# Turning activation tiles by transposing DMAs instead of TensorE, with the norm weights applied token-major

**Trace summary.** One profiled execution on the slowest core, in us unless ns is written; L12 is line 12 of the kernel. 1 busy time (PEld: TensorE's weight loads), 2 busy tenths in 40 slices (PEclk: granted clock), 3 DMA queues, 4 the chain that ended last, 5 costly groups with the idle time before them and its releaser, 6 DMA issues.

```text
span 924.0 us, 17029 instructions; the slowest of 8 cores (920.2 to 924.0 us)
## 1 busy us (share of the span) xinstructions
PE 886.1 (96%) x5791; PEld 460.4 (50%) x5791; DVE 436.1 (47%) x670; ACT 383.1 (41%) x679; POOL 163.1 (18%) x289
## 2 busy tenths in 40 slices
PE   3999999999999999999999999999999999999995
PEld 2454455445455544444764645646454444444463
DVE  3375587487566754597322211212213444444445
ACT  2674766685475556545321211111123333333323
POOL 6413103101300311232110000100011122121112
PEclk9998999999999999999999999999999999999998
DMA  9966637506667683953099860410641232332311
GB/s 184 157 158 143 108 70 227 163 13 167 184 79 167 167 225 101 192 149 92 13 146 168 120 92 1 63 30 1 91 103 32 68 97 71 75 95 52 97 61 58
DMA packets 70124, 98.81 MB, mean 107 GB/s; under 512 B 4363, under 2 KB 53131, under 8 KB 70025
## 3 DMA queue, kind: packets, MB, share of 16 engines
q1 hardware_dynamic: 40409, 68.33, 26.6%
q0 software_dynamic: 29632, 29.40, 23.1%
HBM read 100.83 MB, written 27.13 MB: 138 GB/s over the span
## 4 chain that ended last, share of the span: by engine, by line
PE 80%; DVE 7%; issue 5%; ACT 4%; DMA 2%; POOL 1%; DVEq 0%; ACTq 0%; SPq 0%; POOLq 0%
PE pg L879 31%; PE pg L1161 16%; PE pg L735 10%; PE pg L1187 6%; PE pg L852 4%; PE pg L767 3%; PE pg L1195 1%; PE pt L717 1%; DMA hist<-sc 1%; DVE L L1757 1%; PE pg L733 1%; PE pt L1178 1%; DMA hst<-xp 1%; ACT V L1246 1%; ACT L L1247 1%
## 5 line engine op out<-in xcount | busy, mean ns | idle before, releaser
L879 PE MATMUL pg<-xn2T,slot 128*128 128x512 bf16 (+1 forms) x1600 | 289.3, 342 | 0.0
L879 PEld LDWEIGHTS pg<-xn2T,slot 128*128 128x128 bf16 x1600 | 155.3, 98 | 128.9 <-issue 3.8
L1991 DVE TENSOR_TENSOR hid<-hid,pg 128x512 bf16<-128x512 bf16 (+1 forms) x110 | 65.3, 594 | 207.7 <-PE pg L879 202.2
L1161 PE MATMUL pg<-wdn,hid 128*128 128x512 bf16 x704 | 156.7, 379 | 0.0
L1246 ACT ACTIVATE hid<-pg 128x512 bf16<-128x512 f32 (+1 forms) x110 | 57.3, 521 | 220.9 <-PE pg L879 220.9
L1161 PEld LDWEIGHTS pg<-wdn,hid 128*128 128x128 bf16 x704 | 68.3, 98 | 79.3
L520 POOL TENSOR_SCALAR ss<-ss 128x1 f32<-128x1 f32 (+1 forms) x65 | 23.8, 366 | 376.1 <-ACT junk L1246 195.3
L735 PE MATMUL pg<-xnT_odd,win 128*128 128x512 bf16 x256 | 60.6, 392 | 2.6 <-DVE xnT_odd L1682 1.6
L2128 DVE TENSOR_TENSOR hd<-hd,pg 128x512 f32<-128x512 f32 x32 | 22.0, 688 | 82.3 <-PE pg L1161 82.3
L735 PE MATMUL pg<-xnT_even,win 128*128 128x512 bf16 x256 | 59.1, 388 | 1.9 <-DVE xnT_even L1682 1.5
L1187 PE MATMUL pg<-wpgs,xn3T 128*128 128x512 bf16 x256 | 60.5, 379 | 0.0
(11 more groups left out here) (254 smaller groups left out, 1118.7 us busy)
## 6 DMA issues: line engine op xcount, KB each, us to landing
u<-uds SPq DMA_DIRECT2D x64, 135.0 KB, 3.5
hst<-xp SPq DMA_DIRECT2D x16, 512.0 KB, 7.2
h1s<-hst SPq DMA_DIRECT2D x16, 512.0 KB, 3.8
hd<-h1s SPq DMA_DIRECT2D x16, 512.0 KB, 5.7
yp<-yb SPq DMA_DIRECT2D x15, 512.0 KB, 3.8
xst<-xp SPq DMA_DIRECT2D x11, 512.0 KB, 6.7
win<-w_in POOLq DMA_DIRECT2D x5, 1024.0 KB, 24.6
slot<-wg POOLq DMA_DIRECT2D x5, 1024.0 KB, 13.1
```

The source lines that it names most:

```text
L879: ins = e.matmul(bk[:, :cn], lhsT=w[:, k, 128 * n:128 * n + 128], rhs=xn2T[min(col, 3)][:, k, c0 - 512 * min(col, 3):c0 - 512 * min(col, 3 ...
L1161: ins = e.matmul(bk[:], lhsT=hid[:, k, tok(i)], rhs=wd[:, k, 512 * half:512 * half + 512], start=(k == 0), stop=(k == 21))
L1991: e.tensor_tensor(out=h_, in0=h_, in1=B.at(("ff", k_, 1))[:, :cn], op=ALU.mult).then_inc(*N("hid", k_))
```

**Starting point.**

| what | value |
|---|---|
| time, median of 3 | 928.11 us (lowest 927.27) |
| the profiled execution: its time, its span | 925.66 us, 924.0 us |
| spans of the 8 cores | 920.2 to 924.0 us |
| TensorE busy (PE) | 886.1 us, 96% |
| VectorE busy (DVE) | 436.1 us, 47% |
| ScalarE busy (ACT) | 383.1 us, 41% |
| DMA queue of SyncE, of GpSimd (share of 16 engines) | 26.6%, 23.1% |
| chain that ended last | PE 80%, DVE 7%, issue 5%, ACT 4%, DMA 2% |

**Computes.**

```python
xn = _rmsnorm(h, norm_mix)                     # x * rsqrt(mean(x*x) + eps) * gain
proj = xn @ w_in                               # 1024 -> 3072: q, f, v, og, ca, cg
o_a = _rmsnorm(hgrn2(q, k, v, f), hgrn_out_norm) * silu(og)
o_b = silu(layernorm(depthwise_conv(ca * sigmoid(cg), width 31)))
h = h + concat(o_a, o_b) @ w_out
xn2 = _rmsnorm(h, norm_ffn)
h = h + (silu(xn2 @ w_ffn_gate) * (xn2 @ w_ffn_up)) @ w_ffn_down    # 1024 -> 2816 -> 1024
h = h + sigmoid(_rmsnorm(h, norm_ple) @ w_ple_gate) * (p @ w_ple_proj)
y = _rmsnorm(h, norm_final)
```

**Modification.** Tiles 4 to 15 of x and all 16 prompt tiles of x2 are no longer turned by TensorE. The norm's scale and the gain are applied together by VectorE in the token-major layout, with the gain row spread over all partitions (`gmix`, `gffn`, two 512 KB loads by SyncE); for x2 this work was ScalarE's before, as it was for x tiles 6 and 7. SyncE then issues one transposing DMA for each tile, from `xtok` to the final place. The x2 tiles 0 to 7 are stored to DRAM token-major, and transposed when they are read back. An `xtok` buffer is free when the DMA from it has landed. Tiles 0 to 3 and 16 of x are left as they were. The repeated edits of one kind are shown once.

```diff
-    x2s = nc.dram_tensor("x2s", [2, 2, 128, 8 * 256], BF16, kind="Internal").ap()
+    x2s = nc.dram_tensor("x2s", [1024, D], BF16, kind="Internal").ap()
...
-    x2st = at("x2st", HID + 25472, [128, 8, 256], BF16)
+    gffn = at("gffn", HID + 25472, [128, D], F32)
...
+    gmix = at("gmix", 91136, [128, D], F32)
...
+    def xtok_free(k):
+        name, i = XTOK[k - 2]
+        return W("xT_ps", i) if name == "xT" and (i < 4 or i == 16) else W("xtok_out%d" % (k % 2), name, i)
...
-        def store_x2(g, half):
-            e.wait_ge(*W("x2st", 4 * g + 2 * half + 1))
-            e.dma_start(out=x2s[g, half, :, :], in_=x2st[:].rearrange("p k t -> p (k t)")).then_inc(*Dm("x2_out", g, half))
+        def turn_x(i):
+            k = XTOK_AT[("xT", i)]
+            e.wait_ge(*W("xn1", i))
+            if i >= 8:
+                e.wait_ge(*W("in_ps", i // 4 - 2, "ca", 3))
+            e.dma_start_transpose(out=xnT_of(i // 4)[:, :, 128 * (i % 4):128 * (i % 4) + 128], in_=xtok[:, k % 2, :]).then_inc(*Dm("xtok_out%d" % (k % 2), "xT", i))
+        def out_x2(i):
+            k = XTOK_AT[("x2T", i)]
+            e.wait_ge(*W("xn2", i))
+            if i < 8:
+                e.dma_start(out=x2s[tok(i), :], in_=xtok[:, k % 2, :]).then_inc(*Dm("xtok_out%d" % (k % 2), "x2T", i))
+                return
+            g = i // 4
+            e.wait_ge(*W("inS_ps", "cg" if g == 2 else "ca"))
+            e.dma_start_transpose(out=xn2T[g][:, :, 128 * (i % 4):128 * (i % 4) + 128], in_=xtok[:, k % 2, :]).then_inc(*Dm("xtok_out%d" % (k % 2), "x2T", i))
...
         def load_x2(g, name):
             e.wait_ge(*W("inS_ps", name))
-            e.wait_ge(*W("x2_out", g, 1))
-            for half in range(2):
-                e.dma_start(out=xn2T[g][:, :, 256 * half:256 * half + 256], in_=x2s[g, half, :, :].rearrange("p (k t) -> p k t", t=256)).then_inc(*Dm("x2_in%d" % g, half))
+            for i in range(4 * g, 4 * g + 4):
+                k = XTOK_AT[("x2T", i)]
+                e.wait_ge(*W("xtok_out%d" % (k % 2), "x2T", i))
+                e.dma_start_transpose(out=xn2T[g][:, :, 128 * (i % 4):128 * (i % 4) + 128], in_=x2s[tok(i), :]).then_inc(*Dm("x2_in%d" % g, i))
...
+        e.wait_ge(*W("consts_all"))
+        for gain, row in ((gmix, nmix), (gffn, nffn)):
+            e.dma_start(out=gain[:], in_=row.partition_broadcast(128)).then_inc(*Dm("g_in"))
         for g in range(NG):
+            if g == 0:
+                turn_x(4)
+                turn_x(5)
+            elif g < 3:
+                turn_x(4 * g + 6)
+                turn_x(4 * g + 7)
             store_u(g, 0)
             store_u(g, 1)
             load_u4(g, 0)
+            if g == 2:
+                load_x(16)
+            if g == 0:
+                turn_x(6)
             store_u(g, 2)
             load_u4(g, 1)
             store_u(g, 3)
             if g == 0:
+                turn_x(7)
                 load_x(8)
                 load_x(9)
                 load_u4(g, 2)
                 load_u4(g, 3)
                 load_x(10)
                 load_x(11)
+                turn_x(8)
+                turn_x(9)
                 continue
             if g == 1:
...
             i0 = 4 * g - 4
             store_h(i0)
             store_h(i0 + 1)
+            store_h(i0 + 2)
             load_h(i0 + 3)
-            store_h(i0 + 2)
+            out_x2(i0)
             load_u4(g, 2)
+            out_x2(i0 + 1)
             store_h(i0 + 3)
             load_u4(g, 3)
-            if g < 3:
-                store_x2(g - 1, 0)
+            out_x2(i0 + 2)
+            out_x2(i0 + 3)
             load_h(i0 + 4)
             load_h(i0 + 5)
             load_h(i0 + 6)
-            if g < 3:
-                store_x2(g - 1, 1)
             if g == 1:
+                turn_x(12)
+                turn_x(13)
                 load_x(14)
                 load_x(15)
-                load_x(16)
             if g == 2:
                 load_x2(0, "v")
                 load_x2(1, "og")
...
+        out_x2(12)
+        out_x2(13)
         store_h(15)
+        out_x2(14)
+        out_x2(15)
...
-            if name == "f" and n == 0:
-                e.wait_ge(*W("xnT", 4 * g + 3))
+            if name == "f" and n == 0 and g == 0:
+                e.wait_ge(*W("xnT", 3))
+            elif name == "f" and n == 0:
+                for i in (4 * g + 2, 4 * g + 3):
...
             if k_ == FIRST_COL2:
-                e.wait_ge(*W("xn2T", 11))
+                for i in (10, 11):
+                    e.wait_ge(*W("xtok_out%d" % (XTOK_AT[("x2T", i)] % 2), "x2T", i))
...
-        transposes(4, "xT", "xnT")
-        transposes(5, "xT", "xnT")
         in_chunk(0, "ca", 2)
         in_chunk(0, "ca", 3)
-        transposes(6, "xT", "xnT")
         for c in range(4):
             out_tile(0, c)
-        transposes(7, "xT", "xnT")
         in_chunk(1, "f", 0)
         in_chunk(1, "f", 1)
...
-        def to_xtok(n, i, src):
-            name = ("xT", "x2T")[n]
-            k = XTOK_AT[(name, i)]
-            r = rows(i)
-            e.wait_ge(*W("rs%d" % n, i))
-            if k >= 2:
-                e.wait_ge(*W(XTOK[k - 2][0] + "_ps", XTOK[k - 2][1]))
-            a(xtok[:r, k % 2, :], src, AF.Copy, ss[:r, n, i:i + 1]).then_inc(*N("xn%d" % (n + 1), i))
...
+        def h_norm(i):
+            k = XTOK_AT[("x2T", i)]
+            e.wait_ge(*W("rs1", i))
+            e.wait_ge(*W("ss1", i))
+            e.wait_ge(*W("h1", i, 1))
+            e.wait_ge(*xtok_free(k))
+            e.scalar_tensor_tensor(out=xtok[:, k % 2, :], in0=hst[:, i % 3, :], scalar=ss[:, 1, i:i + 1], in1=gffn[:], op0=ALU.mult, op1=ALU.mult).then_inc(*N("xn2", i))
...
-                e.wait_ge(*W(XTOK[k - 2][0] + "_ps", XTOK[k - 2][1]))
+                e.wait_ge(*xtok_free(k))
+            if 4 <= i < 16:
+                if i == 4:
+                    e.wait_ge(*W("g_in"))
+                e.scalar_tensor_tensor(out=xtok[:, k % 2, :], in0=x_home(i), scalar=ss[:, 0, i:i + 1], in1=gmix[:], op0=ALU.mult, op1=ALU.mult).then_inc(*N("xn1_v", i))
+                C.also(("xn1", i), "xn1_v", i)
+                return
...
             if g:
                 z_scaled(g - 1, 0)
                 z_scaled(g - 1, 1)
-                if g < 3:
-                    x_turned(4 * g + 4)
                 z_scaled(g - 1, 2)
-                if g < 3:
-                    x_turned(4 * g + 5)
                 z_scaled(g - 1, 3)
                 if g < 3:
                     x_norm(4 * g + 6)
...
                 state_step(0, 0)
                 state_step(0, 1)
                 state_step(0, 2)
-                x_turned(4)
+                x_norm(6)
                 state_step(0, 3)
-                x_turned(5)
                 conv_in(0, 2)
                 conv_in(0, 3)
-                x_turned(6)
-                x_turned(7)
+                x_norm(7)
                 head_sums(0, 0)
                 head_sums(0, 1)
                 head_out(0, 0)
...
             scores_out(g, 2)
             scores_out(g, 3)
             conv_in(g, 1)
-            if g < 3:
-                x_turned(4 * g + 6)
-                x_turned(4 * g + 7)
             conv_in(g, 2)
             conv_in(g, 3)
             if g == 3:
...
             state_step(g, 3)
             residual(i0 + 1)
             residual(i0 + 2)
+            h_norm(i0)
             head_sums(g, 0)
             head_sums(g, 1)
             head_out(g, 0)
             head_sums(g, 2)
-            x2_turned(i0)
+            h_norm(i0 + 1)
+            head_out(g, 1)
             residual(i0 + 3)
-            head_out(g, 1)
             head_sums(g, 3)
             head_out(g, 2)
-            x2_turned(i0 + 1)
             head_out(g, 3)
+            h_norm(i0 + 2)
             if g == 3:
                 e.wait_ge(*W("cstS"))
                 e.tensor_scalar(out=ufs[:, :, :, 30:34], in0=cstS[:].rearrange("p c (i t) -> p c i t", t=4), scalar1=0.5, scalar2=None, op0=ALU.mult, op1=ALU.bypass).then_inc(*N("ufs_new"))
                 break
-            x2_turned(i0 + 2)
-            x2_turned(i0 + 3)
+            h_norm(i0 + 3)
             for c in range(4):
                 cat_out(g, c)
             if g == 1:
...
         unit(4)
         samples(7)
         unit(5)
-        for s in range(4):
+        for s in range(3):
             residual(12 + s)
+        h_norm(12)
         unit(6)
-        x2_turned(12)
-        x2_turned(13)
+        h_norm(13)
+        residual(15)
         unit(7)
-        x2_turned(14)
-        x2_turned(15)
+        h_norm(14)
         for k_ in range(8, NU):
             samples(k_)
             unit(k_)
+            if k_ == 8:
+                h_norm(15)
```

More of the change, by code:

```diff
@@ L136, in build_once @@
     convp = din("convp", [128, 4 * 4 * 8])
-    nfin = din("nfin", [1, D])
+    nfin = din("nfin", [1, D]); nmix = din("nmix", [1, D]); nffn = din("nffn", [1, D])
     yp = dout("yp", [2048, D]); ys = dout("ys", [128, 8 * TS])
@@ L727, in in_chunk @@
```

(62 more changed lines are left out.)

**Effect.** Slower: a run takes 3.9% more time than it did.

The changed kernel takes 963.91 us (median), against 927.69 us for the kernel before in the same session: 1.0393 times as long, 95% interval 1.0365 to 1.0422. The profiled execution has a span of 961.3 us, on cores of 954.1 to 961.3 us.

A forecast was written before the change was run, and what follows sets the result against it. The prediction took TensorE to bound the kernel, busy in 886.1 of 924.0 us. From 928.1 us it took off 15.5 us for transposes and added 6.5 us of latency: 919 us, range 906 to 946 us.

The forecast's parts named there:

- the sum: Whole kernel: 928.1 us before, less 15.5 us saved on TensorE, plus 6.5 us of latency, gives 919 us.
- 224 transposes: TensorE, 12 x and 16 x2 tiles: eight transposes per tile removed, worth 14.8 to 16.1 us, nearly all on the path.
- 4 to 8 us: Estimated time for one 256 KB turn by DMA, from plain stores and x2 loads.
- 1 to 2 us for all later places, where a tile is due tens of microseconds before its use: All places after group 1's start: latency coming back was put at 1 to 2 us in total.
- one common 5 us: Start of group 1: x tile 7's norm and turn, and the first norm's wait for a gain row, together 5 us.
- The strongest way to the other side: All four groups: turns of 15 us or more, two buffers alternating, some 10 us lost each, about 950 us.

**Why the prediction was wrong.**

The forecast was 919 us, 1% faster, with a range of 906 to 946 us; the time was 963.9 us, 3.9% slower. The forecast gave a slowdown of over 2% a chance of 0.25, for a reason that explains only a small part of it.

**The saving is real, and smaller than the sum had it.** 224 transposes were to be worth 14.8 to 16.1 us. With 20 of the 28 tiles (10.6 us at that rate) turned by DMA, the other eight given back to TensorE, and the gain rows and x tile 16 loaded early, the kernel took 922.3 us against 925.8, 3.5 us faster. Of the missing 7 us, 5.6 can be seen: the convolution waited 6.4 us for a residual on VectorE, against 0.8 us in the kernel before. That VectorE's new order of residuals and norms is what causes this was not tried.

**The duration of a turn was about right, except beside the feed-forward weight loads.** 4 to 8 us were estimated from plain DMAs; the sixteen turns from SBUF before 350 us landed in 3.1 to 6.0 us. Of the last four, around two 1 MB weight loads, the first landed in 5.9 us and the others in 10.0, 16.1 and 12.9 us, and in up to 17.8 us with the lists reordered. By the Trainium skill, "DMA: Bandwidth & Descriptors", section "Latency and other measured facts", a transposing DMA moves 261 GB/s where its middle dimension is not contiguous; at that rate a 256 KB turn would take 1.0 us, an estimate. The shortest turn of the changed kernel took 3.1 us from issue to landing, latency included. The same page of the Trainium skill, section "Queues, rings and completion order", has each engine alternate between its queues packet by packet. That would explain why a queue of small packets loses against weight loads (29,600 more packets under 512 B than before), but no run varied the packets, so it is argued and not shown.

**The step that failed is "1 to 2 us for all later places, where a tile is due tens of microseconds before its use".** In its place the turns of x2 tiles 12 to 15 alone cost 16.5 us. The step asked only whether the tile itself is due in time. The turned tiles were; the only one that TensorE waited for is x tile 7. What was not asked is what stands behind a turn. SyncE issues in order, so in the changed kernel a load of the convolution's history stood behind a turn that waited for a norm: it was issued at 411 us, and TensorE stood 14.6 us. With the history loads put ahead of the last turn they were issued earlier but took 12.8 to 15.9 us to land, against 7.9 and 8.7 us in the kernel before; with the four turns back on TensorE no wait for them was left. Whether they were slow because the queue serves what was issued first, or because the turns load the DMA engines, was not separated. And VectorE waits in order for a free buffer, with work for TensorE behind it: with the history loads moved ahead of the turns, tile 13's turn of 15.5 us held VectorE's cast of a history tile, and TensorE stood 5.8 us.

**The main cause**, with 16.5 of the 36 us lost, is the turn of x2 tiles 12 to 15 by DMA, between 372 and 428 us, while the next feed-forward weights are loaded. With these four tiles alone back on TensorE the kernel took 947.4 us, 16.5 less. That edit also gave their norms back to ScalarE; the share of the norms was not measured by itself. Moving the history loads one turn ahead, and leaving the turns, gave back 5.1 us, so it is not the place of the loads alone.

**Two more parts are the order of loads, not the turns.** The diff moved the load of x tile 16 behind two turns and behind stores that wait for VectorE. The turns were issued 3 us before the stores, so it was the stores that held it. Put ahead of both, 13.2 us came back (950.7 us). The prediction has no term for this move. The gain rows were loaded behind the wait for the last input weights; loaded before it, 7.4 us came back (956.5 us). The prediction saw this wait, but put one common 5 us down for it and for x tile 7's turn. They cost 7.4 and about 5 us, the latter measured by giving x tiles 4 to 7 back to TensorE with the other gaps mostly closed, against only two times that lie 3 us apart. The four parts, 16.5 + 13.2 + 7.4 + 5 = 42 us, agree within that uncertainty with the 41.6 us between the changed kernel and the one with all four mended (922.3 us).

**The strongest way to the other side** was to be turns of 15 us or more in all four groups, with two buffers in alternation, at 950 us. Turns of 15 us came, but only beside the weight loads of the feed-forward layer; those before 350 us took 3.1 to 6.0 us. VectorE did wait for a buffer as this way had it, but only for the last tiles: 3.4 us in the changed kernel, and 7.9 us in one step once the history loads stood ahead of the turns.

**The clock was left out of the sum behind later gaps.** After the 14.6 us gap the granted clock was 0.60 for the 7 us behind it, and sixteen matmuls took 6.04 us instead of 3.63. The two gaps at 222 and 402 us add 22 us of waiting, while the two edits that remove them (x tile 16's load, x2 tiles 12 to 15 on TensorE) gave back 29.7 us; the slow clock is a part of that difference. Over the whole kernel TensorE was busy only 4.3 us less, where the 224 transposes had been 14.8 to 16.1 us of its time: so some 11 us, an estimate from these numbers, went into matmuls at the lower clock.

**What to carry to other kernels.**

Before a DMA takes over work that an engine did in line, list what is issued behind it on its queue and what waits for its buffer, and take the price of the DMA from that stretch of the kernel: beside large loads on another queue it was three to five times the usual one here. A moved load is a change of its own: check, for each engine that works in order, what its new place puts it behind. Take tiles off the bounding engine only where no such loads are in flight and where it does not await what stands behind the turn; here 20 of 28 tiles were worth taking, and the other eight lost more than all gained.

**What the runs showed of the hardware.**

- A 256 KB transposing DMA of [128, 1024] bf16 from SBUF to SBUF landed 3.1 to 6.0 us after issue in the sixteen turns before 350 us, and mostly 10 to 17.8 us when issued beside two 1 MB weight loads on the other queue (10.0, 16.1 and 12.9 us in the changed kernel). Reading eight tiles back from DRAM with a transpose took 5.0 us each, median.
- Issuing one took SyncE 1.23 to 1.36 us in most cases, against 0.3 to 0.6 us for a plain load or store of such a tile, and up to 7.8 us beside the weight loads. Plain loads can be held as well: one history load of the changed kernel took 5.1 us to issue. During this time SyncE issues nothing else.
- A turn is cut into about a thousand packets of under 512 B, an estimate from the 29,600 such packets more that 28 turned tiles made.
- TensorE's granted clock fell with each of the four long gaps of the changed kernel (7.1 to 14.6 us), to 0.58 to 0.77 in the stretches that hold them or follow them, and was still low (0.58 to 0.65) in the 7 to 8 us behind three of them.
